# A hybrid encoder step: order of DMA issues at two stage starts, and block ends without GpSimd's drain

**Trace summary.** How to read it: one execution, slowest core, us unless ns; L and a number is a source line. 1 busy time by engine, 2 the same in 40 slices (tenths; PEclk the granted TensorE clock), 3 DMA queues, 4 the chain that set the end, 5 groups by cost and what they waited for, 6 DMA issues and landing times. The chain is left out here.

```text
span 1774.1 us, 26428 instructions
## 1 busy us (share of the span) xinstructions
PE 1654.1 (93%) x10427; PEld 780.2 (44%) x10427; DVE 500.4 (28%) x1163; ACT 485.7 (27%) x1146; POOL 202.2 (11%) x187
## 2 busy tenths in 40 slices
PE   7999999988889799999989999958999999999996
PEld 3545664555455355555535555432333333333332
DVE  2111200766764233333213333331211111111110
ACT  2254311555643345444210010101111111111111
POOL 0000000222222000000000000010111111111112
PEclk9999999999999899999899999968999999999998
DMA  4523100310037311010291222454999999999983
GB/s 144 158 70 107 48 0 1 105 37 30 24 100 244 98 40 50 30 59 18 89 362 60 95 83 72 187 194 185 379 383 389 412 391 394 403 401 388 408 329 81
DMA packets 82932, 312.72 MB, mean 176 GB/s; under 512 B 18488, under 2 KB 42336, under 8 KB 69232
## 3 DMA queue, kind: packets, MB, share of 16 engines
q1 hardware_dynamic: 62928, 230.95, 34.2%
q10 hardware_dynamic: 7344, 54.85, 7.4%
q0 software_dynamic: 12560, 25.52, 5.6%
HBM read 278.56 MB, written 54.20 MB: 188 GB/s over the span
## 5 line engine op out<-in xcount | busy, mean ns | idle before, releaser
L2282 PE MATMUL ps<-eg,xsT 128*32 128x512 f32 x1152 | 173.5, 604 | 4.5 <-DVE hid L2229 3.2
L2282 PE MATMUL ps<-ed,hT 128*32 128x512 f32 x1152 | 169.6, 593 | 6.2 <-DMA fd<-w_expert_down 4.6
L1537 PE MATMUL ps<-wg,xt 128*128 128x512 f32 x384 | 174.0, 601 | 0.0
L2282 PE MATMUL ps<-fg,xsT 128*32 128x512 f32 x384 | 173.0, 604 | 0.0
L2282 PE MATMUL ps<-eu,xsT 128*32 128x512 f32 x1152 | 169.6, 593 | 2.4 <-DMA fu<-w_expert_up 2.3
L2282 PE MATMUL ps<-fu,xsT 128*32 128x512 f32 x384 | 169.3, 594 | 0.0
L2282 PE MATMUL ps<-fd,hT 128*32 128x512 f32 x384 | 169.3, 594 | 0.0
L2217 DVE TENSOR_TENSOR xsT<-ps,wnT 128x512 f32<-128x512 f32 x48 | 30.9, 686 | 451.5 <-PE ps L2290 451.5
L286 PE MATMUL ps<-wbuf,wide 128*128 128x512 f32 (+1 forms) x360 | 145.5, 559 | 3.3 <-DMA wbuf<-w_in 2.8
L2024 PE MATMUL ps<-wo,mgT 128*128 128x512 f32 x288 | 131.3, 611 | 7.9 <-ACT mgT L1871 5.1
L2180 ACT ACTIVATE ys<-ps,slots 128x512 f32<-128x512 f32 x48 | 30.3, 683 | 319.8 <-PE ps L2282 277.7
(11 more groups left out here) (343 smaller groups left out, 2205.7 us busy)
## 6 DMA issues: line engine op xcount, KB each, us to landing
eg<-w_expert_gate SPq DMA_DIRECT2D x23, 2048.0 KB, 20.5
eu<-w_expert_up SPq DMA_DIRECT2D x23, 2048.0 KB, 21.4
ed<-w_expert_down SPq DMA_DIRECT2D x23, 2048.0 KB, 20.0
fg<-w_expert_gate ACTq DMA_DIRECT2D x7, 2048.0 KB, 18.0
fu<-w_expert_up ACTq DMA_DIRECT2D x7, 2048.0 KB, 15.7
fd<-w_expert_down ACTq DMA_DIRECT2D x7, 2048.0 KB, 15.8
gt<-g_dram SPq DMA_DIRECT2D x9, 1024.0 KB, 5.8
wbuf<-w_in SPq DMA_DIRECT2D x7, 1024.0 KB, 7.4
```

The costliest lines, as they stand in the source:

```text
L1537: mm = pe.matmul(ps[2 + (n + j) % 2][:, :], x, wg[j][:, k, :], start=(k == 0), stop=(k == KC - 1))
L2282: last = pe.matmul(bank[c, :], rows[:, c], mine if q < 3 else other, start=start, stop=stop)
```

**Timings so far.**

| what | value |
|---|---|
| median of 3 runs | 1774.23 us |
| the profiled execution's own time, and its span | 1775.9 us, 1774.1 us |
| TensorE matmul busy | 1654.1 us (93%) |
| VectorE, ScalarE, GpSimd busy | 500.4, 485.7, 202.2 us |
| mean granted TensorE clock | 0.971 of full |
| w_out, two loads of 2 MB, first issued at 888.2 | 15.5 and 20.5 us to landing |
| first gather of expert rows, issued at 1193.49 for 1.05 us | gathers land in 4.1 us at best, 22.6 median |
| last add to y_sample, issued at 1763.71 for 1.55 us | such adds land in 4.4 us at best, 20.1 median |

**Task.**

```python
rec, (q, k, v), (ga, gb) = mixer_inputs(h, ...)      # one projection of rms_norm(h)
o_rec, state = hgrn2_scan(*rec, s0)                  # recurrence, chunks of 64
o_att = attend(q, k_banded, v_banded, bias, valid, sinks)
merged = sigmoid(ga) * (y_rec @ w_branch[:512]) + sigmoid(gb) * (o_att @ w_branch[512:])
h = h + merged @ w_out
# hierarchical MoE: a group by softmax, then 2 of its 8 experts (32 experts in all)
x = rms_norm(h, w_norm_ffn)
pg = softmax(x @ w_router_group + b_group)
le = (x @ w_router_expert + b_expert)[chosen group]
y = h + sum over 2 experts of weight * (silu(x @ wg[e]) * (x @ wu[e])) @ wd[e]
```

**Patch.** Four things are moved or left out. In attention, the load of the second tile's rows and the store of the first gates come ahead of the 34 small copies (`vmn`, and the new rows of the caches) on SyncE. In merge, the eight loads of routing tables move from ScalarE's queue to the start of GpSimd's stream, and the first expert's three weight loads move from merge's start to its steps 2, 3 and 4. All six blocks are made with `no_gpsimd_drain=True`.

```diff
-        block = ctx.enter_context(nc.Block())
+        block = ctx.enter_context(nc.Block(no_gpsimd_drain=True))
...
@@ attend, sync
                     sp.dma_start(vm[h * META:(h + 1) * META, h * HD:(h + 1) * HD],
                                  T.akv[0:META, MT, RW + k * HD:RW + (k + 1) * HD]).then_inc(s_vm, 16)
+
+            def store(t, number):
+                sp.wait_ge(s_gs, GJ * number + GJ)
+                sp.dma_start(T.g_dram[t, :, 0:GJ * 512], gb[:, :, :].rearrange("p j n -> p (j n)")).then_inc(s_gw, 16)
+
+            def load(t, number, buf):
+                sp.wait_ge(s_gj, GJ * number - GJ)
+                sp.dma_start(xt[:, buf, :], T.xn_dram[t]).then_inc(s_xt[buf], 16)
+
+            load(1, 2, 0)
+            store(ST, 0)
+            with nc.allow_non_contiguous_dma(reason="small tables"):
                 for j in range(STREAMS):
                     sp.dma_start(vmn[META:META + SLEN, j, :],
                                  T.akv[j * SLEN:(j + 1) * SLEN, ST, RW:2 * RW]).then_inc(s_sv, 16)
...
                     sp.dma_start(A.k_sample[0, j, WIN - SLEN:WIN].rearrange("w k d -> w (k d)"),
                                  T.akv[j * SLEN:(j + 1) * SLEN, ST, 0:RW]).then_inc(s_out, 16)
...
-            load(1, 2, 0)
-            store(ST, 0)
             with sp.Fori(1, PT // 2) as i:
...
@@ merge, gpsimd
+            with nc.allow_non_contiguous_dma(reason="router"):
+                pool.dma_start(wr_group[:, :, :], A.w_router_group[0].rearrange("(p k) n -> p k n", k=KC)).then_inc(s_wr, 16)
+                pool.dma_start(wr_expert[:, :, :], A.w_router_expert[0].rearrange("(p k) n -> p k n", k=KC)).then_inc(s_wr, 16)
+                pool.dma_start(bias[:, 0:NG], A.b_router_group[0].partition_broadcast(P)).then_inc(s_in, 16)
+                pool.dma_start(bias[:, 2 * NG:], A.b_router_expert[0].partition_broadcast(P)).then_inc(s_in, 16)
+                pool.dma_start(group[:, :], A.c_group).then_inc(s_in, 16)
+                pool.dma_start(ids[:, :], A.c_rows).then_inc(s_in, 16)
+                pool.dma_start(before_[:, :], A.c_before).then_inc(s_in, 16)
+                pool.dma_start(tokid[:, :], A.c_tokens).then_inc(s_in, 16)
             pool.wait_ge(s_mh, 1)
             pool.wait_ge(s_wr, 32)
...
@@ merge, scalar
-            with nc.allow_non_contiguous_dma(reason="router"):
-                act.dma_start(wr_group[:, :, :], A.w_router_group[0].rearrange("(p k) n -> p k n", k=KC)).then_inc(s_wr, 16)
...
-                act.dma_start(tokid[:, :], A.c_tokens).then_inc(s_in, 16)
             own = unit_experts(0)[0]
-            act.dma_start(T.eg[0][:, :, :], A.w_expert_gate[0, own].rearrange("(p k) f -> p k f", k=KC)).then_inc(T.s_eg[0], 16)
-            act.dma_start(T.eu[0][:, :, :], A.w_expert_up[0, own].rearrange("(p k) f -> p k f", k=KC)).then_inc(T.s_eu[0], 16)
-            act.dma_start(T.ed[0][:, :, :], A.w_expert_down[0, own].rearrange("(p k) f -> p k f", k=FF // P)).then_inc(T.s_ed[0], 16)
-
             for s in range(STEPS):
...
                     act.copy(mgT[:, 512:], ps[5][:, :]).then_inc(s_mc, 1)
+                if s == 2:
+                    act.dma_start(T.eg[0][:, :, :], A.w_expert_gate[0, own].rearrange("(p k) f -> p k f", k=KC)).then_inc(T.s_eg[0], 16)
+                if s == 3:
+                    act.dma_start(T.eu[0][:, :, :], A.w_expert_up[0, own].rearrange("(p k) f -> p k f", k=KC)).then_inc(T.s_eu[0], 16)
+                if s == 4:
+                    act.dma_start(T.ed[0][:, :, :], A.w_expert_down[0, own].rearrange("(p k) f -> p k f", k=FF // P)).then_inc(T.s_ed[0], 16)
```

**After the run.** Faster: a run takes 0.83% less time than it did.

The changed kernel takes 1759.41 us, the median of 4 runs (1758.33 to 1761.73), against 1774.67 us before (4 runs). The ratio is 0.9917, 95% interval 0.9904 to 0.9931: 14.7 us less (12.2 to 17.0). The spans of the two profiled executions differ by 17.2 us (1774.1 and 1756.9).

The account below looks back on a forecast made before the run. The prediction took the kernel to be bound by TensorE, busy for 93% of the span, so gains come only where it stands still. It summed 9 + 5.4 + 2 + 3 = 19 us, giving 1755 us, range 1747 to 1765.

Parts of the forecast that it names:

- attention: In attention, storing the first gates ahead of the small copies removes TensorE's 8.0 us stall less 0.6, plus 1.5 clock: 9 us.
- the start of experts: At experts' start, without the drain GpSimd arrives sooner but the gather must still land: 2 of the 15.9 us go.
- merge's start: In merge, mgT's copy is freed and TensorE waits only for w_out's first half, at 903.7: 4.4 us plus about 1 clock.
- the end: At the kernel's end, the last add lands in 4.4 us at best and the table load leaves the tail: 3 us.
- The 1 us of clock: At merge's start, about 1 us of clock gained on top of the 4.4 us of shorter wait.
- The way in which the forecast would have ended slower: In merge, eight tables taking 10.9 us each on GpSimd arrive 38 us late, kernel about 1794 us; chance of slower 0.02.
- The first expert's loads: In merge, the moved expert loads are needed 230 us later and cost nothing.

**Why the prediction was right in sum and wrong in its parts.**

The forecast was 1755 us (1747 to 1765), 19 us less, as the sum of four gains; 1759.41 us were measured, 14.7 less. The direction and the range held, but that the sum came so near is in part luck, since errors cancelled: two terms were too small (attention 9 us for 11.8, the start of experts 2 for 2.7), two too large (merge's start 5.4 for under 2, the end 3 for 0.2), and a cost in front of attention was not foreseen.

**The main cause is the store of attention's first gates.** With only that store moved ahead of the small copies (the load of the second tile's rows, beside it on the queue, moved along; the wait that vanished was one for the store), the kernel took 1760.35 us against 1775.85. In the four traces with the store behind the copies attention takes 327.9 to 329.0 us, in the three with it ahead 316.3 to 316.5, whatever else was changed: about 11.8 us. The prediction gave this term 9 us: the 8.0 us for which TensorE stood less 0.6 that stays, and 1.5 for the clock. The mechanism was right, the clock's part too small. Between the score transposes before the wait and those two groups later, the kernel before needs 25.6 us, three more kernels with the late store 26.9 to 27.1, and those with the early one 15.27 each. The wait is 8.0 to 9.0 us of that and the clock behind it 2.2 to 3.0. The stretches show it; columns are us, busy time of TensorE, weight loads, VectorE, ScalarE and GpSimd with instructions, the granted clock, the DMA share and GB/s. Before the change:

```profile
605.90:613.80 7.90, 0.00 (x0) 0.00 (x0) 0.00 (x0) 2.87 (x7) 0.00 (x0) 0.64 0.47 160
613.80:617.00 3.20, 3.18 (x13) 2.15 (x14) 0.81 (x6) 1.05 (x3) 0.24 (x1) 0.50 0.00 0
617.00:620.00 3.00, 3.00 (x7) 1.38 (x7) 1.23 (x5) 0.58 (x1) 0.00 (x0) 0.77 0.01 3
```

And the changed kernel, at the same work:

```profile
606.00:611.00 5.00, 5.00 (x24) 2.86 (x23) 2.04 (x10) 1.88 (x6) 0.24 (x1) 1.00 0.12 26
```

After 7.9 us without a matmul the first products ran at half clock (0.50, that is 1.2 of 2.4 GHz); without the pause they ran at full clock. The Trainium skill, TensorE: Matmul & The Clock Gate, Part 1, says that the array's clock passes half of its pulses or all of them, by how busy it has lately been; the trace agrees, with 0.50 granted behind the pause and 1.00 where there is none.

**Merge's start: 5.4 us forecast, 1.5 measured less 0.8 for the clock.** The step that failed is the landing of w_out. The prediction took 15.5 us from the trace of before. There the tables stood behind w_out on the same queue, ScalarE's: the first took 10.91 us to issue. On GpSimd's queue they move beside it, and w_out landed after 18.1 to 18.3 us in the three traces that have them there from merge's start, after 15.5 to 15.6 in the three with the tables on ScalarE. When GpSimd was made to hold the tables back until w_out had landed, it landed after 15.5 us again, TensorE's wait fell from 3.58 to 0.76 us and the kernel took 1754.17 us. In the first 8 us of merge the DMA engines moved 264 GB/s at 0.94 busy with the tables beside w_out, and 304 GB/s at 0.85 with them behind:

```profile
877.60:885.60 8.00, 7.96 (x25) 4.12 (x26) 2.26 (x7) 1.28 (x1) 4.37 (x9) 1.00 0.94 264
```
```profile
877.60:885.60 8.00, 7.61 (x23) 3.76 (x24) 2.27 (x7) 1.32 (x2) 0.00 (x0) 1.00 0.85 304
```

The first is the changed kernel, the second the one with the tables held back. The Trainium skill, DMA: Bandwidth & Descriptors, Queues, rings and completion order, says that a DMA engine takes turns between the queues that have work for it; these landings agree, 18.3 us on two queues at once and 15.5 one after the other. The 1 us of clock did not come either: the wait of 3.58 us left the first products at half clock, and the 32 took 16.63 us instead of 15.87. In the two other traces with the tables beside w_out the waits were 3.33 and 3.49 us and the 32 products took 15.67 us, so what such a wait costs in clock differs from trace to trace.

**The start of experts: 2 us forecast, 2.7 measured.** In four traces without the drain the first transposes start 14.2 to 15.2 us after the last rank products, in the three with it 16.9 to 17.0. What ends the wait is now the gather, as forecast. The term came out small because the gather's 4.1 us to landing were counted from the end of its issue. They run from its start: in the changed kernel the gather was issued at 1180.42 and landed 4.3 us later, and TensorE began at 1184.74. Before the change it was issued at 1193.49 and had landed 4.2 us later, 2.8 us before TensorE began.

**The end: 3 us forecast, 0.2 measured.** The forecast took GpSimd's drain at the block's end to be gone, so that only the landing of the last add would hold the end (4.4 us, again counted from the end of its issue). That step failed: the overflow stage has a drain of its own, the `pool.drain()` behind its first memset, and it now holds GpSimd instead. These lines give the drain that ended last (count, min/median/max ns, start) and the last add's time from the start of its issue to its landing, before the change:

```profile
L2078 POOLq DRAIN  x1: 8902/8902/8902, 1762.2 to 1762.2; - x1
DMA to landing us min/median/max: 4.4/4.4/4.4
```

And in the changed kernel:

```profile
L2414 POOLq DRAIN  x1: 9368/9368/9368, 1746.1 to 1746.1; - x1
DMA to landing us min/median/max: 5.7/5.7/5.7
```

The first drain ended 2.9 us after the last add had landed, the second 3.1 us after it; the overflow stage's wait for the adds stands behind its drain and found them landed. What did leave the tail is the work behind the drain, ScalarE's table load with it: from the drain's end to the span's end it is 3.0 us before and 1.4 after. But the last add now lands about 1 us later (5.4 to 5.7 us after its issue in the four traces without the block's drain, 4.4 to 4.5 in the three with it), which takes most of that back. So between the issue of the last add and the span's end lie 10.4, 10.4 and 10.5 us with the drain, 9.9 to 10.2 without. Why the add lands later, and what the end would take without the overflow stage's own drain, was not tried.

**What was not foreseen.** In all four traces without the drain attention starts 1.2 to 2.4 us later than in the three with it (561.1 to 561.6 against 559.2 to 559.9). Up to 519 us all seven lie within 0.8 us of each other. From 532 to 538 us the four without the drain run at half clock for part of the time (0.72 granted) and the three with it do not (1.00), which costs the four about 1.7 us; the changed kernel and the one before:

```profile
532.00:535.00 3.00, 2.82 (x7) 1.40 (x8) 0.35 (x3) 2.07 (x6) 0.00 (x0) 0.63 1.04 389
535.00:538.00 3.00, 3.00 (x8) 1.41 (x7) 0.00 (x0) 1.92 (x4) 0.87 (x1) 0.80 1.05 393
```
```profile
532.00:535.00 3.00, 3.00 (x11) 1.56 (x12) 0.09 (x1) 2.32 (x7) 0.00 (x0) 1.00 1.04 388
535.00:538.00 3.00, 3.00 (x23) 2.52 (x22) 0.00 (x0) 1.67 (x3) 1.12 (x1) 1.00 1.05 393
```

Just ahead of it one wait of TensorE is 0.46 to 0.47 us in the four and 0.25 in the three. That this quarter of a microsecond tips the clock is argued, not shown.

**What stays open.** The parts do not add: 15.6 us for the store alone and 9.4 us for all but the store, against 14.7 for both. The stages show where. Merge's steps behind the first product with w_out take 275.3 us before the change and 271.9 to 274.4 in the six other traces. There it is the clock: with the store alone moved, which touches nothing in merge, the same 825 matmuls keep TensorE busy for 1.7 us less than before, and the stage is 1.7 us shorter; the kernel before, then the one with the store alone moved:

```profile
908.16:1183.48 275.32, 263.25 (x825) 136.10 (x825) 92.90 (x280) 26.84 (x79) 18.56 (x19) 0.96 0.38 141
```
```profile
895.95:1169.54 273.59, 261.52 (x825) 135.48 (x825) 92.92 (x280) 26.82 (x79) 18.54 (x19) 0.97 0.38 142
```

Experts take 559.4 to 563.3 us in the seven traces, and the order nearly follows TensorE's waits for the shared experts' weights, 4.2 us in the shortest and 6.9 to 7.0 in the two longest. DMA is 0.99 to 1.01 busy from 1250 to 1650 us before the change, at 383 to 400 GB/s, so what is gained ahead of experts may be given back there; that is argued, not shown. The kernel before and the changed one both have long weight waits (6.9 and 6.8 us), the two with one half of the change shorter ones (5.5 and 4.7). With one trace of each kernel it is open whether the long and the short ones belong to the kernel or to the execution; why they differ was not tried.

The way in which the forecast would have ended slower, tables that take 10.9 us each to issue on GpSimd, was far off: they took 0.54 to 0.57 us, and the router's were there at 885.5, long before merge's step 2 needs them. The first expert's loads, moved to 920, 952 and 984 us, cost nothing, as forecast: experts waits for none of them.

**What to carry to other kernels.**

Where an engine waits for a store, look at what stands ahead of the store on its queue: 34 small copies of 0.4 to 0.6 us each cost the tensor engine 8 us and the clock 2 to 3 more, and putting the store first shortened attention by 11.8 us. A load that is moved to an idle queue no longer stands behind the big load on the old one but beside it: hold it back by the big load's semaphore if the big load is waited for first (1759.41 to 1754.17 us here). A wait that a profile puts on a block's end is worth only what remains when the next wait behind it is subtracted: 2.7 us where the gather's landing came next, 0.2 us where the next stage began with a drain of its own.

**What the runs showed of the hardware.**

One load of 16 KB took 10.91 us to issue on ScalarE's queue behind two loads of 2 MB, and held back ScalarE's own copies; the same load took 0.57 us on GpSimd's. Eight tables of about 0.3 MB in all, moved beside w_out's 4 MB, put off the first half's landing by 2.8 us and the second's by 5.2. A pause on TensorE cost clock behind it: 32 products took 15.67 to 16.63 us behind pauses of 3.33 to 6.71 us, in six traces, and 13.97 us behind one of 0.76. And GpSimd's drain, with indirect adds under way, ended 2.9 to 3.1 us after the last of them had landed, in all seven traces, at a block's end or behind the next stage's memset alike.
